# Token blocks of the last strip between transposes and state steps, in a two-layer hybrid diffusion block

### What is the reference?

```
ux = adaln(xs, norm1_w, sh1x, sc1x) @ w_in          # the same for context rows: uc
pool_x = pool_mixer(ux[..., :o_ssd], pool_w, pool_scale)
ssd_c, ssd_x = ssd_bidirectional(ssd_prep(uc...), ssd_prep(ux...), ...)   # chunks of 128 tokens, both directions
q, k = rmsnorm(q, q_norm_w), rmsnorm(k, k_norm_w)   # per head of 128
qx, kx = apply_axial_rope(qx, rope), apply_axial_rope(kx, rope)
attn_x = latent_attention(qx, [kc; kx], [vc; vx])   # 4 query heads, 2 key heads
mix_x = concat(pool_x, ssd_x, attn_x) @ w_out
xs = xs + g1x * mix_x
xs = xs + g2x * swiglu(adaln(xs, norm2_w, sh2x, sc2x), w1, w3, w2)
```

### What was edited?

- The fourth strip leaves the loop over strips. Each of its blocks of 128 tokens (six in layer 0, four in layer 1) becomes an event that runs both halves of the weight in one go into bank 0 or 1 in turn. The events lie between the transposes, the cumulative sums and the state steps.
- Norm and rotation of query heads 0 and 1 (`q01`) move from the fourth strip into this list. Those of heads 2 and 3 (`q23`) go behind attention units 1 to 4, with a buffer of their own for the sine part.
- Pooling goes behind the scores of unit 0 and waits for the last state step. The transposes use bank 2 alone, the fifth of them bank 0. All five state steps now stand ahead of unit 0, and the SSD chunks begin at unit 1 instead of unit 2.
- In layer 0 the last two modulation steps of the strip and their total move into the list. The first weight split of the output projection goes behind unit 7. `x_w` moves to another place in memory, so that GpSimd waits for the modulation steps before it writes it.

```diff
+            return 0 if k == 4 else 2        # tr_bank
...
-            ev = [("tr", "x", 0), ("tr", "x", 1), ("tr", "b", 0), ("tr", "k", 0), ("tr", "k", 1), ("cs",), ("q23", 0),
-                  ("pool", 0), ("pool", 1), ("q23", 1), ("tr", "q", 0)]
-            ev += states[:1] + [("q23", 2)] + states[1:2] + [("q23", 3)]
-            states = states[2:]
+            blocks = [("block", i, t) for i, t in enumerate(range(tok_from(l, 3), TT))]
+            ev = [("tr", "x", 0), blocks[0], ("cs",), ("q01", 0), ("tr", "x", 1), ("mod_steps",), blocks[1], ("tr", "b", 0), ("q01", 1), blocks[2]]
+            if l < DEPTH - 1:
+                ev += [("mod_total",), blocks[3], states[0], ("mod_turn",), blocks[4], states[1], ("q01", 2), states[2], ("q01", 3), blocks[5], states[3],
+                       ("tr", "k", 0), ("tr", "k", 1), ("tr", "q", 0), states[4]]
+            else:
+                ev += [states[0], blocks[3], states[1], ("q01", 2), ("tr", "k", 0), states[2], ("q01", 3), ("tr", "k", 1), states[3],
+                       ("tr", "q", 0), states[4]]
+            states = []
+            after_unit = {1: ("q23", 0), 2: ("q23", 1), 3: ("q23", 2), 4: ("q23", 3), 7: ("w_out_tile",)}
...
-                if todo and not states:
+                if todo and u:
                     last_c = todo.pop(0)
                     ev.append(("ssd", last_c))
-                for _ in range(2):
-                    if states:
-                        ev.append(states.pop(0))
+                if u == 0:
+                    ev += [("pool", 0), ("pool", 1)]
...
+                if u in after_unit:
+                    ev.append(after_unit[u])
...
+                def square_heads(seq):            # ScalarE
+                    act.wait_ge(tok_free, tok_count(l, (0, 2, 3)[seq] + 1))
...
+                    act.activation(qk_sq[:, 2 * t0:12, :].rearrange("p a n -> p (a n)"),
+                                   qk[:, (2, 0, 1)[seq], t0:TT, :].rearrange("p t n -> p (t n)"), ACT.Square).then_inc(qksq_ready, 1)
...
-                    for j in range(4):
+                    for j in range(4 if i == 0 else 2):      # TensorE, token_blocks
...
+                    elif e[0] == "block":
+                        i, t = e[1:]
+                        pe.wait_ge(tok_free, tok_count(l, 3) + (i - 1 if i >= 2 else i - 5))
+                        for half in range(2):
+                            n = base + N_FEAT + N_TOK - 2 + half
+                            pe.wait_ge(lo_ready, n + 1)
+                            for k in range(4):
+                                kk = 4 * half + k
+                                for q, (hs, ws) in enumerate(((h_hi, w_hi), (h_lo, w_hi), (h_hi, w_lo))):
+                                    ins = pe.matmul(banks[:, i % 2, 0:256], hs[:, kk, t * P:(t + 1) * P], ...)
...
                     elif e[0] == "pool":
...
+                        pe.wait_ge(st_ready, l * INCS["st_ready"] + STEPS)
```

More of the change, by code:

```diff
@@ L216, in hybrid_kernel @@
         rope_t = put("rope_t", [P, 1024], at=MX0 + 8 * PW)
+        rope_t_last = put("rope_t_last", [P, 1024], at=END)
         qk_sq = put("qk_sq", [P, 12, P], at=MX0 + 8 * PW + 4096)
@@ L250, in hybrid_kernel @@
         x_dt = put("x_dt", [P, DIRS, 256], at=S0 + 19456)
-        x_w = put("x_w", [P, 2, DIRS, 256], at=S0 + 19456)
+        x_w = put("x_w", [P, 2, DIRS, 256], at=M0 + 4 * TT * 256 + 8 * T)
         gn_sq = put("gn_sq", [P, T], at=S0 + 9216)
@@ L375, in tr_bank @@
         def tr_bank(k):
-            return 2 if k % 2 == 0 or k >= 5 else 0
+            return 0 if k == 4 else 2
         tile_base = [l * N_TILES for l in range(DEPTH)]
@@ L744, in rotary_sine @@
                     sv = rope_s.rearrange("p (g h e) -> p g h e", h=2, e=32)
-                    tv = rope_t[:, :].rearrange("p (g h e) -> p g h e", h=2, e=32)
+                    if seq == 2:
+                        pool.wait_ge(mod_sum_pe, (turn_of[3] if l == 0 else DEPTH * N_MOD - 1) - ON_PE + 1)
+                    tv = (rope_t_last if seq == 2 else rope_t)[:, :].rearrange("p (g h e) -> p g h e", h=2, e=32)
                     for half in range(2):
@@ L750, in _ @@
                 rotary_sine(0)
-                rotary_sine(1)
                 ev, units, two_buffers = mixer_events(l)
@@ L754, in _ @@
                 for e in ev:
-                    if e == ("q23", 2):
-                        rotary_sine(2)
+                    if e in (("q01", 2), ("q23", 2)):
+                        rotary_sine(1 if e[0] == "q01" else 2)
                     elif e[0] == "state":
                         if n_st == 0:
+                            for k in range(KC - 4, KC):
+                                slot, before = slab_at[3 if l == 0 else DEPTH * N_MOD - 1, k]
+                                pool.wait_ge(mod_used[slot], before + 1)
                             pool.wait_ge(ws_ready, l * INCS["ws_ready"] + 1)
@@ L772, in _ @@
                             pool.wait_ge(xw_ready, l * INCS["xw_ready"] + n_st + 1)
-                            for k in range(KC - 4, KC):
-                                slot, before = slab_at[3 if l == 0 else DEPTH * N_MOD - 1, k]
-                                pool.wait_ge(mod_used[slot], before + 1)
                             for d in range(DIRS):
@@ L784, in _ @@
                         else:
-                            pool.wait_ge(st_pe, l * INCS["st_pe"] + STEPS)
+                            pool.wait_ge(tile_done, tile_base[l] + N_FEAT + N_TOK)
                             pool.wait_ge(c_both_landed, 64 * (l + 1))
@@ L980, in head_root @@
                                    scale=1.0 / HEAD_DIM).then_inc(qkrt_ready, 1)
-                for n in range(N_TOK):
+                def square_heads(seq):
+                    act.wait_ge(tok_free, tok_count(l, (0, 2, 3)[seq] + 1))
+                    if seq:
+                        act.wait_ge(qkss_ready, l * INCS["qkss_ready"] + seq)
+                    else:
+                        act.wait_ge(pooled_ready, l * INCS["pooled_ready"] + 2)
+                    t0 = tok_from(l, 2) if seq else 0
+                    act.activation(qk_sq[:, 2 * t0:12, :].rearrange("p a n -> p (a n)"),
+                                   qk[:, (2, 0, 1)[seq], t0:TT, :].rearrange("p t n -> p (t n)"), ACT.Square).then_inc(qksq_ready, 1)
+                for n in range(N_TOK - 2):
                     N = base + N_FEAT + n
@@ L985, in _ @@
                     st = n // 2
[L986 to L989, removed]
+                    if l == 0 and n == 3:
+                        mod_rows_out(2)
+                    if n == 2:
+                        head_root(0)
                     if n % 2 == 0:
@@ L997, in _ @@
                             act.wait_ge(tile_done, N + 1)
+                            if st == 2:
+                                split_hi(N + 2)
                         if st == 0:
@@ L1002, in _ @@
                     if st != 1:
[L1004 to L1011, removed]
+                        square_heads(st // 2)
                     if st == 1:
@@ L1031, in _ @@
                 for e in ev:
-                    if e == ("q23", 0):
-                        head_root(2)
+                    if e in (("q01", 1), ("q23", 1)):
+                        head_root(1 if e[0] == "q01" else 2)
+                    elif e[0] == "mod_total":
+                        if l == 0:
+                            mod_rows_out(3)
+                    elif e[0] == "block":
+                        i, t = e[1:]
+                        if t < TT - 1:
+                            act.wait_ge(tok_ready, tok_count(l, 3, True) + i + 1)
+                        else:
+                            act.wait_ge(tile_done, base + N_FEAT + N_TOK)
+                        act.activation(qk[:, 1, t, :], banks[:, i % 2, 0:256], ACT.Copy).then_inc(tok_free, 1)
+                    elif e == ("q23", 0):
+                        square_heads(2)
+                    elif e[0] == "w_out_tile":
+                        split_hi(base + N_FEAT + N_TOK)
                     elif e[0] == "tr":
@@ L1087, in _ @@
                             act.wait_ge(pv_pe, l * INCS["pv_pe"] + u + 1)
+                            if h == 0:
+                                act.wait_ge(qkss_ready, l * INCS["qkss_ready"] + 3)
                             act.activation(mix[:, 4 + h, a:b], banks[:, 7, 0:b - a], ACT.Copy).then_inc(pv_out, 1)
@@ L1421, in _ @@
                 for n in range(N_FEAT):
-                    if n >= 3:
+                    if 3 <= n < 7:
                         split_lo(base + n + 1)
+                    if n == 6:
+                        split_lo(base + N_FEAT)
                     if XBC0 <= n < XBC0 + 4:
@@ L1461, in rotate @@
                     link(dve.tensor_tensor(v, v, rope_c, ALU.mult))
-                    dve.tensor_tensor(v, v, rope_t[:, :], ALU.add).then_inc(qk_ready, 1)
-                for n in range(N_TOK):
```

(63 more changed lines are left out.)

### What does the profiler show before the change?

How to read it: one execution, slowest core, us unless ns; L and a number is a source line. 1 busy time by engine, 2 the same in 40 slices (tenths; PEclk the granted TensorE clock), 3 DMA queues, 4 the chain that set the end, 5 groups by cost and what they waited for, 6 DMA issues and landing times.

```text
span 1602.8 us, 22334 instructions
## 1 busy us (share of the span) xinstructions
PE 1546.2 (96%) x9086; PEld 1395.8 (87%) x9086; DVE 877.5 (55%) x1192; ACT 592.0 (37%) x896; POOL 139.3 (9%) x150
## 2 busy tenths in 40 slices
PE   6999979999999999999999999997999999999999
PEld 4899858899999999999999997995888788888887
DVE  4687777555765555455544358448656433333333
ACT  6634446634522112222112246354645422222223
POOL 0230133011000000000000024014101000000000
PEclk9999979999999999999999999998999999999999
DMA  9555300022443333333331132230013233333322
GB/s 364 171 174 177 86 1 1 1 65 58 143 150 125 131 131 108 129 125 118 125 127 54 47 89 74 67 92 1 1 48 98 80 93 103 92 92 95 90 87 82
DMA packets 204220, 156.05 MB, mean 97 GB/s; under 512 B 8740, under 2 KB 189804, under 8 KB 204012
## 3 DMA queue, kind: packets, MB, share of 16 engines
q1 hardware_dynamic: 202700, 150.16, 30.3%
q10 hardware_dynamic: 1440, 4.78, 0.8%
HBM read 151.52 MB, written 2.10 MB: 96 GB/s over the span
## 4 chain that ended last, share of the span: by engine, by line
PE 86%; DVE 7%; ACT 4%; issue 2%; POOL 1%; DMA 0%; SPq 0%; POOLq 0%; DVEq 0%; ACTq 0%
PE banks L1786 69%; PE banks L1904 6%; PE banks L2023 2%; PE banks L1930 1%; PE banks L2000 1%; DVE w_lo L1224 1%; PE banks L2037 1%; DVE mod_sum L1249 1%; PE banks L2061 1%; DVE nrm L1326 1%; PE banks L2001 1%; DVE h_lo L1320 1%; ACT nrm L885 1%; PE banks L1738 1%; PE banks L1725 0%
## 5 line engine op out<-in xcount | busy, mean ns | idle before, releaser
L1224 DVE TENSOR_TENSOR w_lo<-raw,w_hi 128x1056 fp32r<-128x1056 f32 x184 | 246.0, 1337 | 300.3 <-ACT w_hi L832 299.4
L1786 PE MATMUL banks<-h_hi,w_hi 128*128 128x384 f32 (+3 forms) x1296 | 386.6, 356 | 10.4 <-DVE h_lo L1320 5.0
L1786 PE MATMUL banks<-h_lo,w_hi 128*128 128x384 f32 (+3 forms) x1296 | 382.6, 353 | 0.0
L1786 PE MATMUL banks<-h_hi,w_lo 128*128 128x384 f32 (+3 forms) x1296 | 382.4, 353 | 0.0
L832 ACT ACTIVATE w_hi<-raw 128x1056 fp32r<-128x1056 f32 x184 | 198.5, 1079 | 252.3 <-PE banks L1786 227.1
L1786 PEld LDWEIGHTS banks<-h_hi,w_hi 128*128 128x128 f32 x1296 | 235.8, 188 | 40.2 <-DVE h_lo L1320 10.9
L1786 PEld LDWEIGHTS banks<-h_hi,w_lo 128*128 128x128 f32 x1296 | 237.8, 189 | 16.7
L1786 PEld LDWEIGHTS banks<-h_lo,w_hi 128*128 128x128 f32 x1296 | 237.5, 189 | 15.8
L1786 PE MATMUL banks<-g_hi,w_hi 128*128 128x384 f32 (+1 forms) x528 | 160.0, 357 | 0.0
L1786 PE MATMUL banks<-g_hi,w_lo 128*128 128x384 f32 (+1 forms) x528 | 159.1, 355 | 0.0
L1249 DVE SCALAR_TENSOR_TENSOR mod_sum<-mod_ring,cond,mod_sum 128x1024 f32<-128x1024 f32 x126 | 158.1, 1296 | 1.4
(11 more groups left out here) (209 smaller groups left out, 1874.1 us busy)
## 6 DMA issues: line engine op xcount, KB each, us to landing
raw<-in_w_dram SPq DMA_DIRECT2D x120, 512.0 KB, 3.8
mod_ring<-in_w_mod_dram SPq DMA_DIRECT2D x96, 512.0 KB, 4.9
raw<-in_w_in_dram SPq DMA_DIRECT2D x32, 512.0 KB, 4.8
raw<-in_w_out_dram SPq DMA_DIRECT2D x16, 512.0 KB, 3.7
raw<-in_w_dram SPq DMA_DIRECT2D x16, 384.0 KB, 3.1
x_in<-in_x_dram ACTq DMA_DIRECT2D x4, 512.0 KB, 7.8
out_dram<-x_out SPq DMA_DIRECT2D x8, 256.0 KB, 2.3
inv_n<-in_count_dram ACTq DMA_DIRECT2D x4, 400.0 KB, 3.1
```

What stands on the lines that cost most here:

```text
L1224: dve.tensor_tensor(w_lo[n % 2][:, :], raw[n % 4][:, :], as_f32(w_hi[n % 2][:, :]), ALU.subtract).then_inc(lo_ready, 1)
L1786: ins = pe.matmul(to(p, a, b), ws[:, w], xs(k, a, b), start=(first and q == 0), stop=(last and q == 2))
```

### How fast was the old version?

| | |
|---|---|
| median of three runs | 1602.95 us |
| profiled execution | 1604.64 us |
| its span in the trace | 1602.8 us |
| TensorE busy | 1546.2 us (96%) |
| VectorE, ScalarE, GpSimd busy | 877.5, 592.0, 139.3 us |
| mean granted TensorE clock | 0.986 |
| chain that ended last | TensorE 86%, VectorE 7%, ScalarE 4%, issue 2%, GpSimd 1% |

### Faster or slower?

The kernel now needs 0.7% more time.

| | kernel before | changed kernel |
|---|---|---|
| median of four runs | 1602.55 us | 1613.72 us (1612.88 to 1614.86) |
| span of the profiled execution | 1602.8 us | 1612.0 us |
| TensorE busy | 1546.2 us | 1544.2 us |
| mean granted clock | 0.986 | 0.987 |

The changed kernel is slower: ratio 1.007, 95% interval 1.0058 to 1.0083, or 11.2 us. The prediction was 1589 us.

The account below looks back on a forecast made before the run. It took TensorE to be bound by chains through other engines between the last strip and the steady attention units, losing about 29 us to waiting and lowered clock. 1603 - 19 + 5 = 1589 us, 1579 to 1600 eight times in ten.

Parts of the forecast that it names:

- TensorE was bound by chains ahead of the first units: Between last strip and steady attention units, chains through other engines bind TensorE; about 29 of 57 us lost, both layers.
- the strip's blocks would fill the waits: Ahead of the first units, the strip's dense blocks, independent of the chains, occupy TensorE's waits; no separate size given.
- The clock went as forecast: In the stretches after the last strip, filled TensorE should keep the higher clock; granted clocks before were 0.62 to 0.84.
- two thirds of 29 us, 19 us, would come back: Between last strip and steady units, 19 of the 29 us lost to waiting and lowered clock are regained, both layers.
- both steps: Blocks laid into the waits, and second pair's norm and rotation off the path to first scores; together 19 us.
- the second pair's work between the units would cost 2 to 3 us a layer, 5 in all: The 5 us also covered heads 0 and 1 in the list, modulation before the first state step, and one-bank transposes.
- only the table load and the scaling were priced: For heads 2 and 3 among attention units, the forecast listed table load 1.28 us and scaling 3.24 us as given back.
- The way to the other side: Strongest counter-case, ahead of and in the first units: about 1609 us; slower by over 0.2% given chance 0.08.
- the chain of heads 0 and 1 would become the new path to the first scores: Ahead of unit 0, no longer hidden under a strip, it idles TensorE at low clock; part of the 1609 us counter-case.
- heads 2 and 3 would stall the first units: In the first attention units, their work stalls the units; part of the 1609 us counter-case, not sized separately.

### Why was the prediction wrong?

- **That TensorE was bound by chains ahead of the first units, and that the strip's blocks would fill the waits: right.** Counted from the first token matmul of its layer, the first SSD chunk starts 14.7 us earlier in layer 0 and 9.9 us earlier in layer 1, part of it because it now stands one attention unit earlier. The clock went as forecast up to there: from the last strip to this chunk 0.96 and 0.94 of the full clock were granted, where it was 0.79 and 0.88.
- **That two thirds of 29 us, 19 us, would come back: about right in size, but not from the blocks alone.** With the norm and rotation of query heads 2 and 3 left out, and all else as changed, the kernel took 1585.1 us, 17.3 us less than before. With that work put back ahead of unit 0, and the blocks still laid into the waits, it took 1601.4 us, 1.1 us less than before. So nearly all of the gain hung on the second pair leaving the path to the first scores. The prediction named both steps and did not price them apart.
- **That the second pair's work between the units would cost 2 to 3 us a layer, 5 in all: wrong, and this step decided the sign.** It costs 28.5 us: 1585.1 us without it, 1613.7 us with it. This is the main cause of the measured outcome. From the first chunk to the output projection, leaving it out took TensorE's idle time from 28.3 to 7.3 us over both layers; another 9.1 us were busy time, the same matmuls at a lower clock. Ahead of unit 0 the same work costs 16.2 us (1601.4 against 1585.1 us), 12 us less than between the units.
- **Why that term was mis-sized.** The prediction set the table load and the scaling (1.28 and 3.24 us) beside busy shares, VectorE 24.9 and TensorE 31.7 of 33 us, and charged about half of their sum. But VectorE's idle time there is no room. In a chunk period (from the start of one SSD chunk to that of the next) of 7.29 us VectorE waited 1.15 us for ScalarE's exponentials and, at its end, 0.62 us for TensorE: for the very loop that it is part of. TensorE spreads the decays, ScalarE takes exponentials, VectorE masks, TensorE uses the masks. Work put into VectorE's queue ahead of the mask, or ahead of the copy that frees a bank, lengthened the loop by about its own length or more. The scaling of the heads took 4.18 us in a unit of its own and made that chunk period 12.3 us instead of 7.3 (measured with each hand-off between ScalarE and VectorE given a unit between its two sides); that period also holds a lower clock.
- **That only the table load and the scaling were priced: too short a list.** Left out of the sum were, in layer 0, VectorE's sum of the squares (1.75 us), its reciprocal (0.23 us) and cosine part (2.4 us), ScalarE's square (1.5 us), and VectorE's waits of 2.68 and 2.87 us for ScalarE. With VectorE's part cut to one block of one head the kernel took 1599.9 us, which gave back 14.1 of the 28.5 us. With the hand-offs given a unit between their sides as well it took 1592.6 us, which gave back another 8.6 us. The table loads that the prediction named cost nothing on their own: with the root replaced by a copy that needs no table the kernel took 1614.7 us.
- **The way to the other side named two things.** It said that the chain of heads 0 and 1 would become the new path to the first scores, and that heads 2 and 3 would stall the first units. The chain did not undo the gain; the stall did, and was by far the larger.
- **A theory that fell on the way.** The trace suggested VectorE's waits at the hand-offs as the cost. With the hand-offs given a unit between their sides and all work kept, the kernel took 1612.8 us, 0.8 us less. The waits showed as a cost (8.6 us) only once VectorE's work was gone from the same places; that waits and work which overlap in one unit add up when they are spread over several fits this, but was not shown by itself.

Not settled: how much a place after the last chunk would cost. It was not tried, since the buffer of the squares lies under rows of the mixers' output that have been written by then. How the last 5.8 us split between ScalarE's squares, its roots with their table loads and GpSimd's sine part was not measured either.

### What carries over to other kernels?

Room on an engine is not read from its busy share. In a loop over several engines in which one is busy nearly all the time, ask of each added instruction what stands behind it in the same queue, and whether the busy engine waits for that; if so, add its whole length, plus its waits, plus the clock that the idle time costs. Work that is moved out of a stage with long waits into a stage that is full is not hidden there: here it cost 16.2 us in the stage with the waits and 28.5 us in the full one.

### What did the runs show of the hardware that was not expected?

- An idle time of 5.46 us in layer 0 of the changed kernel cost more than itself: the 24 matmuls of a chunk's output behind it took 2.85 us instead of 1.59 (from the first of them to the next chunk: 217.18 to 220.03 us, against 241.39 to 242.98 us behind no idle time). Over 211 to 231 us the granted clock was 0.74, so part of it ran at the lower level, 1.2 GHz.
- ScalarE's table load took 1.28 us, and the activations on either side of it followed within 0.03 us (225.27 to 225.29, 226.57 to 226.58). The Trainium skill ("ScalarE: Activation LUTs", section "What ACT_TABLE_LOAD costs") gives about 1283 ns for the load, which agrees, and a further 1380 ns of draining for every switch, which no line of this trace shows.
- The twelve scalings of a query pair took 3.24 us in one place and 4.72 us in another, where GpSimd multiplied beside them (both begin near 181.74 us, GpSimd for 2.47 us); GpSimd's product for a chunk took 1.40 us alone and 2.67 us beside VectorE's rotation. The Trainium skill ("GPSIMD Engine Reference", section "Key points") says that the two share their interfaces to SBUF and contend where a VectorE instruction has two inputs in SBUF; these rows agree.
